# Input projection: GpSimd begins the next batch's BT table only when VectorE's S5 chain of the batch is done

**Profiler page.** How to read it: one execution, slowest core, us unless ns; L and a number is a source line. 1 busy time by engine, 2 the same in 40 slices (tenths; PEclk the granted TensorE clock), 3 DMA queues, 4 the chain that set the end, 5 groups by cost and what they waited for, 6 DMA issues and landing times.

```text
span 1431.7 us, 29146 instructions
## 1 busy us (share of the span) xinstructions
PE 1376.2 (96%) x10652; PEld 1241.7 (87%) x10652; DVE 938.6 (66%) x1584; ACT 597.1 (42%) x1460; POOL 590.8 (41%) x654
## 2 busy tenths in 40 slices
PE   5999899989999999999999999999999999999996
PEld 3799899988988888888799999999999998886664
DVE  6527786774466666788797565555566557766767
ACT  6524344436465656534643333332232335443330
POOL 4888866871133323333233344344234423000362
PEclk9899999999999999999999999999999999999998
DMA  9431435334454453622234444445543469976741
GB/s 338 123 103 46 115 96 132 103 88 150 121 193 135 161 165 126 185 91 74 69 95 150 150 134 149 148 141 170 176 140 117 145 236 353 392 253 243 265 176 67
DMA packets 182233, 225.99 MB, mean 158 GB/s; under 512 B 17324, under 2 KB 120816, under 8 KB 182128
## 3 DMA queue, kind: packets, MB, share of 16 engines
q1 hardware_dynamic: 179248, 212.87, 46.3%
q10 hardware_dynamic: 2880, 11.72, 2.1%
HBM read 164.53 MB, written 58.85 MB: 156 GB/s over the span
## 4 chain that ended last, share of the span: by engine, by line
PE 62%; DVE 6%; ACT 4%; issue 3%; POOL 1%; DMA 1%; POOLq 0%; ACTq 0%; DVEq 0%; SPq 0%
PE bank L2343 29%; PE bank L2260 13%; PE bank L301 3%; PE bank L1674 2%; PE bank L1128 2%; PE bank L1137 2%; PE bank L1634 2%; PE bank L2274 2%; ACT hp L1724 1%; PE bank L1139 1%; PE bank L1170 1%; PE bank L1161 1%; ACT vp L1275 1%; PE bank L1088 1%; PE bank L1095 1%
## 5 line engine op out<-in xcount | busy, mean ns | idle before, releaser
L2260 PEld LDWEIGHTS bank<-split 128*128 128x128 f32 x924 | 173.4, 190 | 63.9 <-issue 17.5
L2260 PE MATMUL bank<-split 128*128 128x512 f32 x924 | 221.5, 397 | 7.4 <-DVE split L2382 7.4
L2343 PE MATMUL bank<-Tlo,rh 128*128 128x272 f32 x640 | 184.7, 289 | 0.0
L2343 PE MATMUL bank<-Thi,rh 128*128 128x272 f32 x640 | 184.2, 288 | 0.0
L2343 PE MATMUL bank<-Thi,rl 128*128 128x272 f32 x640 | 184.0, 288 | 0.0
L301 PE MATMUL bank<-hT_hi,whi 128*128 128x384 f32 (+1 forms) x504 | 167.0, 331 | 1.9 <-DVE wlo L291 1.7
L301 PE MATMUL bank<-hT_lo,whi 128*128 128x384 f32 (+1 forms) x504 | 165.1, 328 | 0.0
L301 PE MATMUL bank<-hT_hi,wlo 128*128 128x384 f32 (+1 forms) x504 | 165.1, 328 | 0.0
L2343 PE MATMUL bank<-hT_lo,rh 128*128 128x272 f32 x480 | 138.5, 289 | 0.0
L2343 PE MATMUL bank<-hT_hi,rl 128*128 128x272 f32 x480 | 138.4, 288 | 0.0
L2343 PE MATMUL bank<-hT_hi,rh 128*128 128x272 f32 x480 | 137.9, 287 | 0.0
(11 more groups left out here) (448 smaller groups left out, 3430.1 us busy)
## 6 DMA issues: line engine op xcount, KB each, us to landing
wada<-w_ada SPq DMA_DIRECT2D x12, 2048.0 KB, 9.1
raw<-w_up SPq DMA_DIRECT2D x40, 512.0 KB, 5.1
wsum<-w_down SPq DMA_DIRECT2D x11, 1024.0 KB, 6.8
wt<-wsum SPq DMA_DIRECT2D x11, 1024.0 KB, 4.0
rA<-sums SPq DMA_DIRECT2D x44, 256.0 KB, 6.0
rW<-wt SPq DMA_DIRECT2D x44, 256.0 KB, 6.0
wraw<-w_in SPq DMA_DIRECT2D x21, 512.0 KB, 4.1
rows<-convrow ACTq DMA_DIRECT2D x16, 577.5 KB, 3.5
```

The costliest lines, as they stand in the source:

```text
L2260: last = pe.matmul(ps[down_bank(q, r)][:], a[:, rows], w, start=(k == 0 and m == 0), stop=(k == KH - 1 and m == 2))
L2343: last = pe.matmul(ps[banks[c]][:, 0:NC], w[:, ks], a, start=(n < 3 and k == 0 and p == 0), stop=(k == 3 and p == 2), skip_group_check=True)
```

**Old kernel.**

| what | value |
|---|---|
| median of 3 runs | 1433.44 us (1433.13 to 1435.28) |
| the profiled execution | 1433.45 us, span 1431.7 us |
| TensorE matmul busy | 1376.2 us (96%) |
| VectorE busy | 938.6 us (66%) |
| ScalarE busy | 597.1 us (42%) |
| GpSimd busy | 590.8 us (41%) |
| granted TensorE clock, mean | 0.986 |
| TensorE's Y matmuls (L664) waiting for cG (L775), 100 to 345 us | 7.4 us in 3 waits, the longest 5.5 us |
| TensorE's K matmuls (L645) waiting for CA (L550), same stretch | 3.7 us in 1 wait |

**Computes.**

```python
h = layer_norm(x) * (1 + sc1) + sh1
u, q, k, v, z, b_raw, a_raw = jnp.split(h @ w_in, SPLITS, axis=-1)
...
bu_re = jnp.einsum('blgj,gpj->blgp', uf, b_re)
bu_im = jnp.einsum('blgj,gpj->blgp', uf, b_im)
...
_, _, h_re, h_im = lax.associative_scan(combine, (A_re, A_im, x_re, x_im), axis=1)
y = einsum('blgp,gjp->blgj', h_re, c_re) - einsum('blgp,gjp->blgj', h_im, c_im) + d * uf
```

**Patch.** GpSimd waits, ahead of its first BT instruction of a batch, also until VectorE's chain of the batch before has signalled s5_H. Nothing else is altered: the instructions, their order on every engine and the buffers stay.

```diff
             tmp9 = ptmp[:].rearrange("p (g m j) -> p g m j", g=GB, j=S5_J)
             tmp8 = ptmp[:, 0:GB * STEP * S5_J].rearrange("p (g m j) -> p g m j", g=GB, j=S5_J)
             pool.wait_ge(on["a_mm"], alone(pool, count(b)))
+            pool.wait_ge(on["s5_H"], alone(pool, count(b)))
             combine(BT[:], tmp8, STEP, B1, B2, en1[:, gs, :], en2[:, gs, :], on["bt_ready"])
             pool.wait_ge(on["bt_ready"], alone(pool, count(b + 1)))
```

**Effect.** Run time stayed within half a per cent, up by 0.23%.

The changed kernel took 1436.70 us (median of 14 runs, 1435.61 to 1438.82), the kernel before 1433.49 us beside it (14 runs, 1431.65 to 1435.28). The ratio is 1.0023, with a 95% interval of 1.0015 to 1.0031: slower by some 3.3 us. The profiled execution took 1438.08 us, its span was 1436.3 us.

What follows compares the result with a forecast made beforehand. TensorE was taken to bound the four batches: about 7 us gained at its waits for cG, 4 given back at the last K waiting for CA, net 3 us, giving 1430.4 us, range 1426.5 to 1435.5.

Steps and rivals of the forecast that it cites:

- the rotation back: VectorE, batches 0 to 2: without BT beside it, it falls from 2.87 + 6.29 to 1.31 + 2.62 us.
- the way from cG of batch 2 to the last K: GpSimd, last batch: BT some 10 us, then phases and CA about 30 us; CA ready near 296 us.
- cG of batch 2 comes 9 us earlier: VectorE's chain of batch 2 was to be done near 255.5 us; before, it ended about 264.7 us.
- 1 to 2 us lost to phases that come late for the first rotation: VectorE's chain of batch 2: 1 to 2 us set against its gains, because GpSimd's phase tables come later.
- the chain would get 5.2 us shorter within the turn: VectorE, batches 0 to 2: keeping BT away shortens each batch's chain by 5.2 us.
- nearly all of TensorE's 7.4 us of waits at Y: TensorE at Y: nearly all of batch 0's 5.5 us wait and the other 1.9 us go, about 7 us.
- The other side: Batches: slowed BT and convolution make the turn exceed TensorE's four blocks; last CA near 303, kernel 1437 us; slower had 0.18.

**Why the prediction was wrong.**

I forecast 1430.4 us, 3 us faster; the changed kernel took 1436.70 us, 3.3 slower by the measured ratio.

**The main cause.** With the wait GpSimd and VectorE form a ring: cG (the end of VectorE's chain of a batch), BT, the phase tables, VectorE's first rotation of the next batch, cG. It takes 57.6 us a turn, while TensorE's four blocks take 54.7 (A of batch 1 to A of batch 2 after, 167.35 to 222.02 us, with no wait between). The ring sets the pace, and CA of the last batch, which TensorE's last K reads, hangs on its end. Relative to the first rotation of batch 0 the last K starts at 179.5 us (179.6 in a second trace) instead of 175.7, and the first matmul behind the batches at 209.4 (210.0) instead of 206.5. That is 2.9 to 3.5 us, against 3.3 by the measured ratio. That it is the order and not the longer program: with the wait turned to a signal that is always there, the stretch from the first rotation to that matmul took 206.97 us and the kernel 0.9991 of before. That it is a ring: 1.25 us more of GpSimd work (a second copy into the phase table rho, 182.66 to 183.91 us) in each batch made each turn 58.9 us and brought the last K 3.6 us later, nearly three times its price.

**Where the gain went.** VectorE's chain of batch 0 did get 5.2 us shorter, and its cG comes 5.24 us earlier (23.06 against 28.30). Two turns of 57.6 us, against 56.8 and 56.3 before, give back 2.1. From cG of batch 2 to the last K it takes 41.23 us instead of 34.33, since BT now lies on that way; this gives back 6.9. Sum: -5.2 + 2.1 + 6.9 = +3.8 us at the last K, of which 0.4 to 0.9 come back until the batches end.

**Right: the rotation back.** I said that it falls from 2.87 + 6.29 to 1.31 + 2.62 us. It did, to the digit.

**Right in its size: the way from cG of batch 2 to the last K.** I put 40.5 us (255.5 to 296); it is 41.2. So the 6.9 us were in the forecast; the gain that was to outweigh them was not there.

**Wrong, the step that failed: that cG of batch 2 comes 9 us earlier.** I added up 5.2 us of the shorter chain and 5 to 6 of an earlier start, less "1 to 2 us lost to phases that come late for the first rotation". It came 3.1 us earlier (138.3 against 141.4). TensorE's Z of batch 2, which the first rotation reads, came 4.2 us earlier (109.4 against 113.6), but the rotation itself only 0.2 (114.4 against 114.6): the late phases cost 4 us there, not 1 to 2. I let batches 1 and 2 follow TensorE, and asked only whether one first rotation comes late; a late one makes the next BT late too. A turn after has three parts, from timelines: from cG over BT to the first phase instruction 9.8 us (206.23 to 216.01), phases 24.0 (to 240.00), first rotation to cG 23.9 (to 263.85). Before, the turn had 1.1 us of overlap in place of the 9.8 (phases began that much ahead of cG), phases 27.9, 2.8 us of idle time until Z came, and 26.8 to cG. So 10.9 us went in, and only 3.9, 2.8 and 2.9 came out.

**Wrong in its size: that the chain would get 5.2 us shorter within the turn.** It lost 2.4 of it again. CA is late as well now and runs beside the convolution taps between the first rotation and the scan: they took 6.55 us (4.13 before).

**Wrong in its size: that nearly all of TensorE's 7.4 us of waits at Y, its matmuls that read cG, go.** In the second trace of the changed kernel 5.4 us of them stay: at Y of batch 0 a transfer ends a wait of 2.0, and the slow turns leave two waits for cG. In the first trace 2.5 us stay, but there TensorE came to the batches 2.4 us later against the first rotation. So TensorE reached the last K 1.5 us earlier than before (3.0 in the second trace), not 7, and waited there 9.0 us (10.6), not 8. The waits of the second trace grew by 4.9 us and the batches by 3.5; of the 1.4 between them some 1.3, an estimate from the next two clocks, lie in TensorE's clock: behind the 5.50 us wait at Y of batch 0 before, the granted clock was 0.68 in the 4 us from 152 to 156 us, behind the 1.99 us wait of that trace it was 1.00.

**The other side.** The way I named as strongest, that the ring becomes longer than TensorE's four blocks and the kernel takes 1437 us, is what happened; I gave it too little weight. I never added up a turn. By my own sizes it is about 54 us: 10 for BT, 30 less 7.4 of CA for the phases (CA 291.68 to 299.05 us before), 26.8 less 5.2 from the first rotation to cG. That is hardly under the 54.7 us, so any excess would have come back in each turn; it was 3.4 us, 1.4 of phases and 2.3 of the slowed taps. Only the clause of that way that the phases gain nothing was off: they gained 3.9 us.

**Not settled.** How much a shorter ring would gain. Moving scan and rotation back ahead of the convolution taps took the wait of the last K for CA away, but made the projection's blocks wait for ScalarE, and the kernel took 1441 us.

**What to carry to other kernels.**

Before you make one engine wait for another's result, look for the way back. If the result that is waited for needs, a batch later, what the waiting engine makes, add up the whole turn and hold it against the period of the engine that sets the pace: here 57.6 against 54.7 us. Work that ran in the shadow of that chain enters the turn at its full length, and contention that is removed at one place can return where the delayed work now runs, here at the taps.

When executions scatter ahead of the change, count from the event that releases the first instruction of the changed stretch.

**What the runs showed of the hardware.**

Beside each other VectorE and GpSimd both slow down here. Three taps take 4.13 us alone and 9.37 us beside BT, whose three instructions took 2.76, 2.70 and 3.26 us there (the first two 1.94 us each ahead of the batches). The phase instructions gave way instead: beside the taps one of 128 x 128 took 1.26 us instead of 0.41, and the taps 4.22. VectorE's rotations out of PSUM were not slowed: two of 64 x 414 took 1.19 us beside CA, and 1.19 us too with GpSimd idle, in the kernel with the wait whose scan was moved ahead of the taps. The Trainium skill (SBUF — State Buffer, section "Who interferes with whom") says that a VectorE instruction with two SBUF inputs contends with a GpSimd instruction that reads SBUF; the taps and the rotation back agree. A small VectorE copy can be held as well: with no wait for the last batch, two copies of 128 x 8 took 1.69 and 2.35 us beside BT instead of 0.18 and 0.17, and each ended within 0.03 us of the GpSimd instruction beside it. So the wait that kept the rotation back and BT apart here moved their contention to the taps: between 100 and 345 us VectorE was busy for 181.1 us (179.0 in the second trace) instead of 174.6.

The same idle time of TensorE was not always followed by the same clock. At Y of batch 0, in the 3 us from 147 to 150 us, the granted clock was 1.00 behind a wait of 1.99 us (second trace of the changed kernel) and 0.50, the lower level of 1.2 GHz, behind one of 2.00 us (the kernel with no wait for the last batch).
